# The order of spread, scores and weighing on TensorE in a sliding-window attention with three engines in turn

## The diff under test

In TensorE's loop over the groups, the spread of the former pair's reciprocals (even groups) and the scores of the group after the next are issued ahead of the weighing of the former group instead of behind it. No instruction is added or removed; ScalarE's, VectorE's, POOL's and SP's programs are the same.

```diff
                     transposes(2 * g + 1)
+                    if g and g % 2 == 0:
+                        spread_inverse(SWA, g // 2 - 1)
+                    if 0 < g < 2 * SWA.pairs - 2:
+                        scores(g + 2)
                     if g:
                         weigh(2 * g - 2)
                         weigh(2 * g - 1)
-                        if g % 2 == 0:
-                            spread_inverse(SWA, g // 2 - 1)
-                    if 0 < g < 2 * SWA.pairs - 2:
-                        scores(g + 2)
                 weigh(SWA.steps - 2)
                 weigh(SWA.steps - 1)
                 spread_inverse(SWA, SWA.pairs - 1)
```

## What the kernel has to compute

```python
def swa_sink_attention(x, pos, k_sh, v_sh, w_q, b_q, sinks, w_o, b_o):
    q = partial_rope(...)                     # 16 heads of 64, 4 key heads
    scores = jnp.einsum('bnqkgd,bnskd->bnkgqs', q, kb) * (A_HEAD_DIM ** -0.5)
    scores = jnp.where(valid, scores, -jnp.inf)      # the last 128 keys
    m = jnp.maximum(jnp.max(scores, axis=-1), sink)
    e = jnp.exp(scores - m[..., None])
    probs = e / (jnp.sum(e, axis=-1) + jnp.exp(sink - m))[..., None]
    out = jnp.einsum('bnkgqs,bnskd->bnqkgd', probs, vb).reshape(B, S, D_MODEL)
    return out @ w_o + b_o
```

## Where the time went without the edit

| | |
|---|---|
| time, three runs | 1484.27, 1484.40, 1484.52 us; median 1484.4 us |
| profiled execution | span 1484.1 us from its first instruction to its last; no other time of it is kept |
| TensorE busy | 1475.0 us, 99% of the span |
| VectorE, ScalarE, POOL busy | 708.6, 435.8, 902.7 us |
| third mixer's attention, groups 2 to 14 | 979.21 to 1023.29 us from the span's start |

### Its profile

The page is one execution under the profiler, slowest core; times in us unless marked ns, Lnnn a source line. Parts: engine busy times, 40 slices in busy tenths (PEclk is TensorE's granted clock), DMA queues, the critical chain, the costliest instruction groups (busy, mean ns, idle before and its releaser), DMA issues.

```text
span 1484.1 us, 19739 instructions
## 1 busy us (share of the span) xinstructions
PE 1475.0 (99%) x7150; PEld 1199.4 (81%) x7150; DVE 708.6 (48%) x863; ACT 435.8 (29%) x884; POOL 902.7 (61%) x719
## 2 busy tenths in 40 slices
PE   9999999999999999999999999999999999999999
PEld 7888677888888888888888888867888888888887
DVE  5674658350046676003541284877777300552253
ACT  3242665141123422001210053766152100221032
POOL 7766035486633597666776656810659666777653
PEclk9999999999999999999999999999999999999999
DMA  6323011233311233332333322400323333233322
GB/s 208 110 89 101 22 44 57 85 100 99 99 58 56 86 108 105 99 99 89 96 99 99 99 71 86 128 30 15 100 72 113 100 99 98 89 97 99 99 85 86
DMA packets 37315, 132.72 MB, mean 89 GB/s; under 512 B 4304, under 2 KB 4736, under 8 KB 37248
## 3 DMA queue, kind: packets, MB, share of 16 engines
q1 hardware_dynamic: 36576, 129.52, 28.2%
q10 hardware_dynamic: 672, 2.23, 0.4%
HBM read 129.59 MB, written 2.10 MB: 89 GB/s over the span
## 4 chain that ended last, share of the span: by engine, by line
PE 97%; ACT 2%; DVE 1%; DMA 0%; issue 0%; SPq 0%; ACTq 0%
PE PS L644 22%; PE PS L645 22%; PE PS L646 22%; PE PS L595 3%; PE PS L596 3%; PE PS L577 3%; PE PS L826 2%; PE PS L669 1%; PE PS L670 1%; PE PS L671 1%; PE PS L1105 1%; PE PS L918 1%; PE PS L933 1%; PE PS L790 1%; PE PS L788 1%; PE PS L789 1%
## 5 line engine op out<-in xcount | busy, mean ns | idle before, releaser
L536 POOL TENSOR_TENSOR W_lo<-W_raw,W_hi 128x1024 fp32r<-128x1024 f32 x238 | 600.5, 2523 | 19.9
L533 POOL TENSOR_TENSOR HOLD<-HOLD 1x1 f32<-1x1 f32 x238 | 63.5, 267 | 544.9 <-PE PS L646 302.4
L644 PE MATMUL PS<-A_hi,W_hi 128*128 128x512 f32 x904 | 352.3, 390 | 0.1
L646 PE MATMUL PS<-A_lo,W_hi 128*128 128x512 f32 x904 | 351.8, 389 | 0.0
L645 PE MATMUL PS<-A_hi,W_lo 128*128 128x512 f32 x904 | 351.7, 389 | 0.0
L534 POOL TENSOR_SCALAR W_hi<-W_raw 128x1024 fp32r<-128x1024 f32 x238 | 247.4, 1040 | 0.0
L644 PEld LDWEIGHTS PS<-A_hi,W_hi 128*128 128x128 f32 x904 | 169.7, 188 | 36.9 <-issue 0.8
L644 PE MATMUL PS<-H_hi,W_hi 128*128 128x512 f32 x512 | 199.2, 389 | 0.0
L645 PE MATMUL PS<-H_hi,W_lo 128*128 128x512 f32 x512 | 199.2, 389 | 0.0
L646 PE MATMUL PS<-H_lo,W_hi 128*128 128x512 f32 x512 | 199.2, 389 | 0.0
L646 PEld LDWEIGHTS PS<-A_lo,W_hi 128*128 128x128 f32 x904 | 169.7, 188 | 35.3
(11 more groups left out here) (346 smaller groups left out, 2045.7 us busy)
## 6 DMA issues: line engine op xcount, KB each, us to landing
W_raw<-in_weights SPq DMA_DIRECT2D x238, 512.0 KB, 3.5
X<-in_x SPq DMA_DIRECT2D x4, 512.0 KB, 7.3
out<-X SPq DMA_DIRECT2D x7, 256.0 KB, 4.2
RELU<-in_ple_in ACTq DMA_DIRECT2D x2, 512.0 KB, 3.6
CONST<-in_constants ACTq DMA_DIRECT2D x1, 849.5 KB, 6.5
PARAM<-in_params SPq DMA_DIRECT2D x1, 320.5 KB, 8.8
SIN<-in_positions ACTq DMA_DIRECT2D x1, 256.0 KB, 3.8
out<-X SPq DMA_DIRECT2D x2, 128.0 KB, 1.7
```

Of the source, the lines that this page charges most:

```text
L533: pool.tensor_tensor(HOLD[:, 1 + s:2 + s], HOLD[:, 0:1], HOLD[:, 0:1], ALU.add)
L536: pool.tensor_tensor(W_lo[:, s, :], W_raw[:, r, :], W_hi[:, s, :].bitcast(F32), ALU.subtract).then_inc(w_lo, 1)
L644: pe.matmul(PS[:, bank, :], W_hi[:, slot, w], hi[:, kk, :], start=first, stop=False)
L646: done = pe.matmul(PS[:, bank, :], W_hi[:, slot, w], lo[:, kk, :], start=False, stop=last)
```

## Measured

Run time stayed within half a per cent, up by 0.18%.

The changed kernel takes 1487.50 us, the kernel before 1484.79 us, medians of 20 runs each. The ratio is 1.0018, with a 95% interval from 1.0012 to 1.0024: slower by 1.8 to 3.6 us, 2.7 us by the ratio. The interval doesn't reach 1, so the difference is small but real. The prediction was 1486.8 us, from 1485.4 to 1488.4, as the same within 0.2%, on the slow side.

A forecast was written before the change was run, and what follows sets the result against it. A loop through TensorE, VectorE and ScalarE was taken to bound the attention stretch, at 7.35 us per pair; six pairs at +0.50 (3.0) less 0.6 at the last gave +2.4 on 1484.4: 1486.8 us, range 1485.4 to 1488.4.

The forecast's parts named there:

- spread ends (waits for the widening): Third mixer's attention, TensorE: spread waits for ScalarE's widened reciprocals, ending 0.53 us after the even transposes; ends 0.43 and 0.59.
- maxima to the next transposes' end: Third mixer's attention: from the start of VectorE's even maxima to the end of the next even transposes, 4.36 us as before.
- six pairs against 7.35: Third mixer's attention: six group pairs, each 0.50 us longer than the old 7.35, cost 3.0 us.
- last pair: Group 14, with no scores behind it: last spread ends 5.34 us after the transposes instead of 5.95, giving back 0.61.
- The mechanism: Third mixer's attention: even maxima queue on VectorE behind the product into MIX, which waits for the later weighing; 0.50 us per pair.
- MIX starts 0.04 after the weighing: VectorE, third mixer's attention: the product into MIX starts 0.04 us after the weighing ends, at 2.88 after the even transposes.
- MIX within 0.1 of the weighing's end: Sign of a right forecast: product into MIX starts within 0.1 us of the weighing's end, instead of 1.36 behind it.
- The new change-over: TensorE, array shape change from scores to weighing: a weighing of 16 takes 1.02 us, with 0.85 and 1.19 as ends.
- The first rival: Scores to weighing drains TensorE for 0.33 us: loop 8.01, net cost 3.4 us, 1487.8 us, slower; chance 0.31.
- The second rival: Maxima not held by MIX, so TensorE's own 6.86 us is the period: 3.5 us less, 1480.9 us; chance 0.07.
- The third: Rival: weighing ends early enough for MIX's old start, pairs stay at 7.35 us, only group 14 gains: 1483.8; chance 0.10.
- The odd groups: Third mixer's attention: odd scores end before VectorE is free and odd exponents before the weighing ends, so they add no wait.

## Review

### Why the prediction was right, point by point

| step, from the end of the even transposes | predicted | measured |
|---|---|---|
| spread ends (waits for the widening) | 0.53 | 0.52 |
| masks and scores | 1.29 | 1.29 |
| weighing of 16 behind scores | 1.02 | 1.05 |
| weighing's end to the product | 0.04 | 0.12 |
| product to maxima | 0.61 | 0.61 |
| maxima to the next transposes' end | 4.36 | 4.36 |
| period | 7.85 | 7.94 |
| six pairs against 7.35 | +3.0 | +3.55 |
| last pair | -0.61 | -0.68 |
| sum | +2.4 | +2.87 |

**The mechanism** was the one named: the even groups' maxima stand behind the product into MIX on VectorE, and the change put that product's own condition, the weighing, behind the scores. The runs on spread or scores alone and on even or odd groups alone each came out by the numbers of this loop, and the run with the product moved took the loss away and left TensorE as the bound, but for 0.59 us in 44.00.

**The term that was mis-sized** is "MIX starts 0.04 after the weighing". I had taken 0.04 from a copy that waits for one thing; the product stands behind three waits, and the hand-over took 0.12. That is 0.08 in five of the six turns and 0.05 in the first, which has two waits: 0.45 together, nearly all of the 0.47 us by which the sum fell short. The weighing's 0.03 adds 0.18; the spread, 0.01 sooner in each turn, and the last pair, which gave back 0.07 more, take most of that away again. The sign "MIX within 0.1 of the weighing's end" was missed by this 0.02.

**The new change-over**, scores to weighing, was bounded from 0 to 0.33. The weight loads do show 0.33 of idle there, put down to issue, twice the 0.17 of other changes. TensorE pays 1.02 - 0.85 = 0.17 for it: 1.02 is the weighing behind scores where TensorE's own next block follows in the chain, with the scores alone moved and with the product moved, and 0.85 are its 16 weight loads. The 1.05 of the table is read to the release of the waiting product, so its 0.03 belongs to the hand-over. The first rival took the 0.33 from a row of another change, scores to transposes, put down to ScalarE; that the same idle time came here was luck, and TensorE did not pay it. By the time alone this rival came as near as the forecast: +3.4 and +2.4, with +2.87 measured and 0.59 a pair, just under the 0.60 from which it was to decide. The rows tell the two apart, since the excess lies behind the weighing and not ahead of it. The rule of the Trainium skill (TensorEngine Tiling (Array Packing), section Tiling Modes) that a change of mode drains TensorE fits the gain of the version with the product moved, where nothing else waits: 6.88 against 7.13 of TensorE's own before.

**The second rival**, TensorE as the bound, was the right account of what the order is worth and the wrong one of this kernel: its period of 6.86 was met, with 6.88, once VectorE and ScalarE were given the order to match. **The third** would have needed the weighing 0.5 sooner than the rows; no step was off by more than 0.08.

**The time itself.** Of the 0.7 us between 1486.8 and 1487.50, 0.4 is the kernel before, whose median of 20 runs is 1484.79 where three had given 1484.4.

**The odd groups** set nothing, as summed. In the changed kernel their maxima no longer wait for scores, and the change in them alone gave a ratio of 1.0004.

### What to carry to other kernels

Before moving a block forward in one engine's order, look at what the reader of its result does just before: if that is an instruction that waits for the block now pushed back, the reader comes later, not sooner. A busy share of 99% hid this loop; what gave it away was one weight load of TensorE that sat 0.23 us for ScalarE in each turn, and VectorE's maxima standing back to back behind a product. Ask also who else waits for a block that is pushed back: the weighing of the next pair waited for the product's bank. And an order of several engines is changed on all of them at once: here TensorE's order alone lost 2.7 us, VectorE's and ScalarE's alone lost 8.0, TensorE's and VectorE's without ScalarE's gave nothing, and the whole gained 3.0.

### What the runs showed of the hardware that was not expected

The order in which VectorE's waits are written changes the hand-over: 0.12 us with three waits ahead of the product and the late one last, 0.09 with two, 0.02 with two and the late one first. It repeats in every turn, but was seen at one instruction of one kernel, and why the first wait is the cheap one was not tried.

The weight loads' idle time at a change of the array's shape (0.33 from scores to weighing) is not what TensorE pays for it (0.17); a price read from the loads alone would have been too high.
